# Rows of an expert moved by indirect DMA instead of by one-hot matmuls, in a two-layer encoder with routed experts

**Trace summary.** One profiled execution on the slowest core, in us unless ns is written; L12 is line 12 of the kernel. 1 busy time (PEld: TensorE's weight loads), 2 busy tenths in 40 slices (PEclk: granted clock), 3 DMA queues, 4 the chain that ended last, 5 costly groups with the idle time before them and its releaser, 6 DMA issues.

```text
span 1795.4 us, 25224 instructions
## 1 busy us (share of the span) xinstructions
PE 1767.0 (98%) x8748; PEld 1448.5 (81%) x8748; DVE 1385.9 (77%) x1256; ACT 1106.6 (62%) x922; POOL 50.6 (3%) x55
## 2 busy tenths in 40 slices
PE   9999999999999999999999999999999999999997
PEld 8987777888799877878878878878888788788786
DVE  6769855444576688688888888898888888988887
ACT  5575353443355644567767677677676777777675
POOL 2001110000000011200000000000000000000000
PEclk9999999999999999999999999999999999999999
DMA  9544455555445444489999999999899999999992
GB/s 334 167 163 161 145 174 186 187 183 191 145 141 183 153 153 156 149 288 362 336 355 350 340 343 365 324 363 362 318 354 362 321 371 332 342 361 338 355 359 88
DMA packets 207743, 478.46 MB, mean 266 GB/s; under 512 B 7936, under 2 KB 12160, under 8 KB 207568
## 3 DMA queue, kind: packets, MB, share of 16 engines
q1 hardware_dynamic: 206576, 474.10, 75.4%
q0 software_dynamic: 1120, 3.73, 0.7%
HBM read 476.75 MB, written 1.05 MB: 266 GB/s over the span
## 4 chain that ended last, share of the span: by engine, by line
PE 94%; issue 2%; DVE 2%; ACT 1%; DVEq 0%; ACTq 0%
PE PB L573 22%; PE PB L575 21%; PE PB L574 21%; PE MB L573 7%; PE MB L575 7%; PE MB L574 7%; PE PB L936 2%; PE MB L989 1%; PE MB L988 1%; PE MB L747 1%; PE PB L596 1%; DVE w_lo L1407 1%; PE MB L723 0%; ACT w_hi L1060 0%; DVE act L1823 0%
## 5 line engine op out<-in xcount | busy, mean ns | idle before, releaser
L1407 DVE TENSOR_TENSOR w_lo<-raw,w_hi 128x2048 fp32r<-128x2048 f32 x455 | 1024.2, 2270 | 258.5 <-ACT w_hi L1060 255.9
L1060 ACT ACTIVATE w_hi<-raw 128x2048 fp32r<-128x2048 f32 x455 | 863.8, 1901 | 237.6 <-PE PB L575 188.6
L573 PE MATMUL PB<-w_hi,e_hi 128*128 128x512 f32 x896 | 356.8, 398 | 2.8 <-DVE w_lo L1407 2.8
L574 PE MATMUL PB<-w_lo,e_hi 128*128 128x512 f32 x896 | 354.5, 396 | 0.0
L575 PE MATMUL PB<-w_hi,e_lo 128*128 128x512 f32 x896 | 354.3, 395 | 0.0
L573 PE MATMUL PB<-w_hi,hT_hi 128*128 128x512 f32 (+2 forms) x608 | 233.1, 383 | 2.7 <-issue 2.7
L575 PE MATMUL PB<-w_hi,hT_lo 128*128 128x512 f32 (+2 forms) x608 | 229.7, 378 | 0.0
L574 PE MATMUL PB<-w_lo,hT_hi 128*128 128x512 f32 (+2 forms) x608 | 229.4, 377 | 0.0
L573 PE MATMUL MB<-w_hi,aT_hi 128*128 128x512 f32 x560 | 226.5, 404 | 1.6 <-DVE aT_lo L1411 1.6
L575 PE MATMUL MB<-w_hi,aT_lo 128*128 128x512 f32 x560 | 221.0, 395 | 0.0
L574 PE MATMUL MB<-w_lo,aT_hi 128*128 128x512 f32 x560 | 220.9, 395 | 0.0
(11 more groups left out here) (298 smaller groups left out, 1641.4 us busy)
## 6 DMA issues: line engine op xcount, KB each, us to landing
raw<-in_moe_w_gate SPq DMA_DIRECT2D x112, 1024.0 KB, 6.9
raw<-in_moe_w_up SPq DMA_DIRECT2D x112, 1024.0 KB, 6.2
raw<-in_moe_w_down SPq DMA_DIRECT2D x112, 1024.0 KB, 6.3
raw<-in_w_in SPq DMA_DIRECT2D x50, 1024.0 KB, 5.1
raw<-in_ffn_w_gate SPq DMA_DIRECT2D x14, 1024.0 KB, 5.0
raw<-in_ffn_w_up SPq DMA_DIRECT2D x14, 1024.0 KB, 5.0
raw<-in_ffn_w_down SPq DMA_DIRECT2D x14, 1024.0 KB, 4.9
raw<-in_w_branch SPq DMA_DIRECT2D x8, 1024.0 KB, 4.9
```

The costliest lines, as they stand in the source:

```text
L573: pe.matmul(out, lhs[0], rhs[0], start=first, stop=False)
L574: pe.matmul(out, lhs[0], rhs[1], start=False, stop=False)
L1060: act_e.activation(w_hi[slot_of(u)][:, 0:n], raw[u % RAW][:, 0:n], ACT.Copy).then_inc(hi_made, 1)
L1407: v.tensor_tensor(w_lo[slot_of(u)][:, 0:n], raw[u % RAW][:, 0:n], w_hi[slot_of(u)][:, 0:n].bitcast(F32), ALU.subtract).then_inc(lo_made, 1)
```

**Old kernel.**

| | before |
|---|---|
| time, median of 3 runs | 1802.63 us (1798.23 to 1803.63) |
| profiled execution: time / span | 1797.16 us / 1795.4 us |
| TensorE matmul busy | 1767.0 us (98%) |
| TensorE weight load busy | 1448.5 us (81%) |
| VectorE busy | 1385.9 us (77%) |
| ScalarE busy | 1106.6 us (62%) |
| GpSimd busy | 50.6 us (3%) |
| chain that ended last | 94% TensorE, 2% issue, 2% VectorE, 1% ScalarE |
| memory read / written | 476.75 MB / 1.05 MB, 266 GB/s over the span |
| first / last gather matmul | 754.4 / 1772.2 us |
| TensorE's granted clock | 0.996 |

**Reference program.**

```python
def swiglu(h, w_gate, w_up, w_down):
    return (jax.nn.silu(h @ w_gate) * (h @ w_up)) @ w_down

def moe_ffn(h, router, w_gate, w_up, w_down):
    logits = (h @ router).astype(jnp.float32)
    top_val, top_idx = lax.top_k(logits, TOP_K)          # TOP_K = 2
    top_w = jax.nn.softmax(top_val, axis=-1)
    gate = jnp.einsum("bske,bsk->bse", jax.nn.one_hot(top_idx, N_EXPERTS, dtype=jnp.float32), top_w)
    out = jnp.zeros(h.shape, jnp.float32)
    for e in range(N_EXPERTS):
        out = out + gate[..., e:e + 1] * swiglu(h, w_gate[e], w_up[e], w_down[e]).astype(jnp.float32)
    return out.astype(h.dtype)
```

**Change tried.** The normed tokens are stored in a memory buffer `h_rows`; the rows of jobs after the first are fetched from it by an indirect DMA of GpSimd into `e_nat`, and turned by eight transposes (`turn_rows`). The result of a job is stored by an indirect DMA in `y_rows`, of two rows a token, one for its first and one for its second expert, which is zeroed ahead. During the last job `y_rows` is read back and GpSimd weights and adds it to `x`. The last job stands apart behind the loop and still goes through the one-hot `scatter`. The row numbers come from the same small matmul as the rows' scale, with two more columns. Beside this, half of the router's matmuls come earlier, a chunk's first transposes come inside the next product, the first steps of the dense part's last product begin before its last piece is ready, the exponents of the gates are taken in ScalarE with a scale, the dummy matmuls that keep TensorE busy are placed and counted otherwise, and the last norm and the stores are divided among engines and halves.

```diff
-WARM_START, WARM_X, WARM_PLACES, WARM_SLOTS, WARM_END = 16, 2, 6, 4, 12
+WARM_START, WARM_X, WARM_ADDED, WARM_SPLIT, WARM_PLACES, WARM_SLOTS, WARM_END = 16, 2, 3, 5, 7, 5, 12
...
+    parts["token"] = np.stack([i, i + P], 1).astype(np.float32)
+    parts["row"] = parts["token"] - 2 * SEQ
...
-                    pool.memset(pickT[:, :].bitcast(F32), 0.0).then_inc(pickT_made, 1)
-                    pool.memset(y_hi[:, :].bitcast(F32), 0.0)
-                    pool.memset(y_lo[:, :].bitcast(F32), 0.0).then_inc(y_lo_made, 1)
+                    pool.memset(row_of[:, :, 2 * NE:], 0.0).then_inc(y_taken, 1)
+                    pool.tensor_copy(r_parts[:, :, 2], T["token"])
+                    pool.memset(y_hi[:, :].bitcast(F32), 0.0).then_inc(y_zeroed, 1)
+                    pool.wait_ge(dve_step, base[("choose", 1, 0)][2] + STAGE_SHAPES["choose"][2])
+                    for t in range(NT):
+                        to = row_of[:, t, 0:2 * NE].rearrange("p (r e) -> p r e", r=2)
+                        second = hot[:, 1, t, :].unsqueeze(1).broadcast_to([P, 2, NE])
+                        pool.tensor_scalar(to, second, float(SEQ), T["row"][:, t:t + 1], ALU.mult, ALU.add
+                                           ).then_inc(ids_made, 1)
+                    pool.wait_ge(ids_made, 2)
+                    pool.tensor_copy(r_parts[:, :, 3], row_of[:, :, 0]).then_inc(ids_made, 1)
                     pool.wait_ge(gained, 4)
+                    for t in range(NT):
+                        pool.dma_start(h_rows[t * P:(t + 1) * P, :], nat[:, t, :]).then_inc(h_stored, 16)
+                    pool.wait_ge(y_zeroed, 1)
+                    for n in range(4):
+                        pool.dma_start(y_rows[n * P:(n + 1) * P, :], y_hi[:, :].bitcast(F32)).then_inc(y_landed, 16)
                     gains(A["final_norm_g"])
+                    pool.wait_ge(dve_step, base[("passes", 1, 0)][2] + STAGE_SHAPES["passes"][2])
+                    last_job = pool.value_load(jobs[0:1, 0:1], min_val=NE - 1, max_val=2 * NE - 1)
+                    pool.wait_ge(h_stored, 32)
+                    pool.wait_ge(h_lo_made, 4)
+                    with pool.Fori(0, last_job) as job:
+                        pool.wait_ge(read_at_made, job + 1)
+                        pool.sem_inc(waited, 1)
+                        pool.indirect_dma_start(e_nat, None, h_rows[:, :],
+                                                bass.IndirectOffsetOnAxis(ap=read_at[:, :], axis=0)
+                                                ).then_inc(e_landed, 16)
+                        pool.wait_ge(write_at_made, job + 1)
+                        pool.sem_inc(waited, 1)
+                        pool.wait_ge(y_taken, job + 2)
+                        pool.sem_inc(waited, 1)
+                        pool.indirect_dma_start(y_rows[:, :], bass.IndirectOffsetOnAxis(ap=write_at[:, :], axis=0),
+                                                y_nat, None, bounds_check=2 * SEQ - 1, oob_is_err=False
+                                                ).then_inc(y_landed, 16)
+                    pool.wait_ge(y_landed, last_job * 16 + 64)
+                    pool.sem_inc(waited, 1)
+                    y_in = (nat[:, 0, :], nat[:, 1, :], sig[:, 1, :], nat[:, 0, :])
+                    def bring(n):
+                        pool.dma_start(y_in[n], y_rows[n * P:(n + 1) * P, :]).then_inc(y_back, 16)
+                    for n in range(3):
+                        bring(n)
+                    pool.wait_ge(dve_step, base[("gates", 1, 0)][2] + STAGE_SHAPES["gates"][2])
+                    for i in range(8):
+                        n, c = divmod(i, 2)
+                        t = n % 2
+                        cs = slice(c * 512, (c + 1) * 512)
+                        if i == 0:
+                            pool.wait_ge(y_back, 48)
+                        if i == 2:
+                            pool.wait_ge(y_added, 2)
+                            bring(3)
+                        if i == 6:
+                            pool.wait_ge(y_back, 64)
+                        pool.wait_ge(unit_used, last_job * N_FFN + (MOE0 + Y_ADD + 3 * i))
+                        pool.sem_inc(waited, 1)
+                        part = y_in[n][:, cs]
+                        pool.tensor_scalar(part, part, weight[:, n // 2, t:t + 1], None, ALU.mult).then_inc(y_scaled, 1)
+                        pool.wait_ge(y_scaled, i + 1)
+                        if n > 1:
+                            pool.wait_ge(y_added, i - 3)
+                        pool.tensor_tensor(x[:, t, cs], x[:, t, cs], part, ALU.add).then_inc(y_added, 1)
...
+            def turn_rows(job):
+
+                pe.wait_ge(e_landed, job * 16)
+                for k in range(KC):
+                    last = pe.transpose(MB[2 + k // 4][:, (k % 4) * P:(k % 4 + 1) * P],
+                                        e_nat[:, k * P:(k + 1) * P], ident)
+                    if k % 4 == 3:
+                        last.then_inc(gathered, 1)
...
-            n_pass = pe.value_load(passes[0:1, 0:1], min_val=1, max_val=2)
-            with pe.Fori(0, n_pass) as ps:
-                with pe.Fori(0, NE) as e:
-                    job = ps * NE + e
-                    src = (e_hi, e_lo)
-                    wide(MOE0, job * NF, 0, src, 1, None, job)
-                    wide(MOE0 + 2, job * NF, 2, src, 1)
-                    scatter(job)
-                    turn_act(NF + job * NF, 1)
-                    ffn_loop(MOE0, job * NF, NF + job * NF, src, 1)
-                    pe.wait_ge(moe_added, job * 4 + 4)
-                    gather(job + 1)
+            last_job = pe.value_load(jobs[0:1, 0:1], min_val=NE - 1, max_val=2 * NE - 1)
+            def expert(job, final):
+                src = (e_hi, e_lo)
+                def ids():
+                    pe.wait_ge(picked, job + 2)
                     gather_r()
-                    turn_back(job + 1)
-                    down(MOE0 + 40, job * NF, NF + job * NF + (NF - 1), 1, True)
+                wide(MOE0, job * NF, 0, src, 1, None, job)
+                wide(MOE0 + 2, job * NF, 2, src, 1)
+                ffn_loop(MOE0, job * NF, NF + job * NF, src, 1, lambda: pe.wait_ge(y_taken, job + 1), None if final else ids)
+                if final:
+                    turn_back()
+                else:
+                    turn_rows(job + 1)
+                down(MOE0 + 40, job * NF, NF + job * NF + (NF - 1), 1, True)
+            with pe.Fori(0, last_job) as job:
+                expert(job, False)
+            expert(last_job, True)
             keep_warm(PB[0], WARM_END)
-            scatter(n_pass * NE)
+            scatter()
...
+            def store_y(job):
+                act_e.wait_ge(y_landed, job * 16 + 64)
                 for c in range(2):
-                    last = act_e.activation(y_hi[:, c * 512:(c + 1) * 512], MB[c][:, :], ACT.Copy)
-                last.then_inc(y_hi_made, 1)
-            def take_back(n):
-                act_e.wait_ge(back_turned, n)
+                    last = act_e.activation(y_nat[:, c * 512:(c + 1) * 512], MB[c][:, :], ACT.Copy)
+                last.then_inc(y_taken, 1)
+            act_e.wait_ge(h_stored, 32)
+            with act_e.Fori(0, last_job) as job:
+                act_e.wait_ge(r_e_made, job + 1)
+                ffn_points(MOE0, job * NF, NF + job * NF, 1, lambda: take_gathered(job + 1))
+                store_y(job)
...
+            def set_write_at(job):
+                dve.wait_ge(y_landed, job * 16 + 64)
+                v.tensor_scalar(write_at[:, :], PB[1][:, 3:4], float(2 * SEQ), None, ALU.add).then_inc(write_at_made, 1)
+            with dve.Fori(0, last_job) as job:
+                def second():
+                    dve.wait_ge(gathered, job * 2 + 2)
+                    dve.wait_ge(r_gathered, job + 1)
+                    set_write_at(job)
+                    v.tensor_copy(r_parts[:, :, 3], row_of[:, :, bass.ds(job + 1, 1)].rearrange("p t o -> p (t o)"))
+                    pick_next(job + 1)
+                def third():
+                    dve.wait_ge(r_gathered, job + 2)
+                    v.tensor_copy(read_at[:, :], PB[1][:, 2:3]).then_inc(read_at_made, 1)
+                dve.wait_ge(r_e_made, job + 1)
+                ffn_points(MOE0, job * NF, NF + job * NF, 1, second, third, lambda: take_gathered(job + 1))
...
+            def pick_rows():
+                one_hot(pick_back, last_job + 1).then_inc(back_picked, 1)
+
+            job = last_job
+            dve.wait_ge(r_e_made, job + 1)
+            ffn_points(MOE0, job * NF, NF + job * NF, 1, pick_rows, None, None, True)
...
-                    for k in range(KC):
-                        if k == 2:
-                            turn_last(1)
-                        h_ready(3, k)
-                        for t in range(NT):
-                            ts = slice(t * P, (t + 1) * P)
-                            o = PB[0][:, t * 2 * NE:(t + 1) * 2 * NE]
```

(181 more changed lines are left out.)

133 lines of the change are left out of this document (45 added, 88 removed).

**Forecast.** The prediction took DMA at 362 GB/s to bound the experts after the change: 352 + 8 MB take 995 us instead of about 1020, a gain near 25 us, hence 1777 us, range 1762 to 1793.

**Outcome.** Run time went down by 2.8%.

| | before | after |
|---|---|---|
| time, median | 1802.26 us (4 runs, 1798.23 to 1803.63) | 1751.34 us (4 runs, 1750.35 to 1752.16) |
| ratio | | 0.9721, 95% interval 0.9706 to 0.9737 |
| profiled execution: time / span | 1797.16 / 1795.4 us | 1750.88 / 1749.1 us |
| mean granted clock of the profiled execution | 0.996 | 0.998 |
| TensorE busy | 1767.0 us | 1727.0 us |

The kernel is 50.9 us faster, 2.8%. The two profiled executions are 46.3 us apart: that of before was 5.1 us faster than the median of its kernel, that of after 0.5 us.

A forecast was written before the change was run, and what follows sets the result against it.

The forecast's parts named there:

- Steps off TensorE: Over the experts: gathers less row transposes 22 us, scatters in the loop 15, one-hot turns 1; 38 us off TensorE.
- The pace passes from TensorE to DMA: Over the experts: transfers limit at 362 GB/s, 995 us for a stage of about 1020, a gain near 25 us.
- the 361 GB/s that 5 us less per expert would take: Each expert's 44.0 MB of weights, coming at 347 GB/s before, would need 361 with 5 us less per expert.
- Added traffic: Row fetches, results, token store, zeroing and reading back: about 10 MB, 28 us at 362 GB/s, partly where queues are idle.
- the 1 us for the end: At the kernel's end: the half-wise last norm and stores may give 1 us more.
- called this part even: In the router: its new order gives about as much as the added dummy matmuls take.
- The way to the other side: Over the experts: indirect transfers disturb weights or GpSimd's additions slow VectorE, eating the gain; about 1810 us; slower: chance 0.05.

**Why the direction was right and the size was not.**

**What sets the measured outcome.** The kernel became 50.9 us faster because TensorE, which is busy over the experts but for 4 us before and 3 us after, has 39.4 us fewer matmul steps there: 46.0 us of gather, scatter, small matmuls and turns against 6.6 us. The direct sign is the reverse experiment: with 52.3 us of dummy matmul steps put back on TensorE and every indirect transfer kept, the kernel took 1801.84 us, 50.5 us more than without them. (This is also the time before the change, by chance, since the dummies are 12.9 us more than the change had taken away.) The other 11.5 of the 50.9 us come from smaller parts, told below.

**Steps off TensorE: right.** The prediction priced eight gathers less seven sets of transposes, eight scatters and the turns at 38 us, by steps from one start to the next and not by recorded durations. The timelines show 39.4 us.

**"The pace passes from TensorE to DMA": this is the step that failed.** The prediction took 362 GB/s, what the queues moved at a DMA share of 1.00, for the limit of the transfers, and so kept 25 of the 38 us. There is no limit there. After the change the experts' stretch moves 368 GB/s with TensorE without a gap until the last expert; with each fetch of rows made four times it moves 382 GB/s in the same time, 1750.73 us; and with one of three products left out of the experts it moves 394 GB/s, where ScalarE at last waits 118.8 us for weights. So the limit in this kernel is near 394, and the 361 GB/s that 5 us less per expert would take stood 8% below it. A DMA share near 1 says that packets were in flight: a piece of 1 MB takes 7.3 us from issue to landing and TensorE uses one every 2.9 us, so two or three are under way at any time. It isn't the share of the bandwidth that is used. The signs of it were in the profile of before, where one of the 40 slices has 371 GB/s and where ScalarE, which takes up the weights first, waits for no piece of the experts' weights. The Trainium skill (HBM Reference, Specifications (TRN2)) puts a core's share at about 358 GB/s with its neighbour streaming too, and a core that streams alone well above it, at about 425. By that rule there was room here with one core running. The traces agree that 358 is no limit (368, 382 and 394 GB/s); 425 was not reached in any run.

**Added traffic: sized about right, and free.** The prediction counted about 10 MB. The queues moved 10.8 MB more, and the page's figures for memory read and written grew by 12.6 MB. With each fetch of rows made four times, 11 MB on top of it, the time stayed the same (1750.73 us).

**What was priced too low.** Had the sum stopped at TensorE's steps and the 1 us for the end, it would have come to 1763 us, 12 us above the measurement. The steps themselves were 1.4 us more than priced, and three things fill the rest.

- The granted clock, about 5 us. In most timed runs of before TensorE seems to fall to its lower level behind the router and to stay there into the first expert. None of these runs was traced; the sign is their mean clock. Those of 1800.53 us and up have 0.991 to 0.994, the three fastest whose clock is known (1798.07, 1798.46 and 1799.51 us) 0.995 or 0.996, and after the change all runs have 0.997 or 0.998. The long fall itself was traced where the kernel before ran with most of its gather and scatter left out, at a mean clock of 0.992: the clock was 0.50 (1.2 GHz) for 20.5 us, with TensorE recorded busy, and it fell at 749 us, among the last of 32 router matmuls of 16 columns with short waits between them. With the router's order and its dummy matmuls alone undone, the changed kernel took 1756.87 us, 5.5 us more, at 0.992 to 0.993. The prediction had called this part even. The profiled execution of before was a lucky one, 5 us faster than the median, and its trace has two falls of only 3.4 us.
- The early parts and the tail, 2.9 and 1.9 us in the traces, against 1 us in the prediction. The early gain is made in layer 0's dense part: from its first transposes to those of the next layer it takes 252.9 us before and 249.3 us in each of five profiles of the changed kernel and its variants. Two waits of TensorE there are gone, 1.6 us ahead of the last product, whose first steps now begin before its last piece is ready, and 1.5 us for the first activation, whose transposes now stand inside the next product. That the router's order brings the experts' start forward is not shown: with it undone they started at 754.72 us, with it at 755.56.
- The start of the first expert, 2.2 us with the last expert's new waits taken off. A wait of 2.8 us for the low part of a piece is gone, and a fall of the clock right behind it (0.71 from 768 to 772 us) that cost some 1.5 us. It was no wait for a transfer: ScalarE had the exponents of the gates and two table loads ahead of the rounding of that piece (760.70 to 765.37 us), and after the change they are done before the first expert. It stayed away when the router's order alone was undone; moving the exponents back was not tried.

**The part that the prediction gave no price: where the transposes stand.** In the changed kernel the first transposes of an expert stand inside the next product. Put back ahead of it, they cost 7.8 us (1759.14 us), because TensorE waits 1.1 us for VectorE's activation in each expert, where the scatter had covered that time. Likewise, when only the gather's and scatter's matmuls were thinned out in the old kernel, it took 1785.67 us, 17.1 us less than before: some 32 us of steps were gone, and 15.8 us came back with TensorE's waits for VectorE. The full gain needs the removed work and the new order together.

**The way to the other side**, a slower kernel, was that indirect transfers disturb the weights, or that GpSimd's additions slow VectorE. Of the first there is no sign: no engine waits for the experts' weights after the change. The second does happen, and is small: the last expert costs 2.6 us of waits.

**What to carry to other kernels.**

Where one engine has no gap, add up its steps from start to start, and take off a bound by transfers only if some engine waits for a transfer; a DMA share of 1.00 was no bound here. To find the real bound, thin out the busy engine's work and read the GB/s at which a consumer begins to wait. Before taking work off the busy engine, list what it covered: each wait that was hidden behind it appears unless the consumer is moved too. Look at the clock of every timed run, not of the profiled one alone, since the one that is shown may have lost less to it than most.

**What the runs showed of the hardware that I had not expected.**

The DMA share goes past 1: 1.01 at 368 GB/s, 1.02 at 382 and 1.04 at 394.

A dummy matmul on plain float32 of 128 columns is recorded as two matmuls and takes 0.22 us (5.36 us for 24), twice the 0.11 us of a 128-column step of the gather, whose operands are rounded.

GpSimd's additions go with longer work of VectorE beside them. The timeline of VectorE after the change, ahead of the additions, at the first of them, and in the one later chunk that has none:

```profile
1629.64 4.59 DVE L1545 TENSOR_TENSOR w_lo<-raw,w_hi 128x2048 fp32r<-128x2048 f32 x2 [0.69 <-ACT w_hi L1181]
...
1647.11 5.60 DVE L1545 TENSOR_TENSOR w_lo<-raw,w_hi 128x2048 fp32r<-128x2048 f32 x2 [1.17 <-ACT w_hi L1181]
...
1719.50 4.49 DVE L1545 TENSOR_TENSOR w_lo<-raw,w_hi 128x2048 fp32r<-128x2048 f32 x2 [1.16 <-ACT w_hi L1181]
```

And that of GpSimd:

```profile
1644.60 2.78 POOL L633 TENSOR_SCALAR nat<-nat,weight 128x512 f32<-128x512 f32 x1 [21.20 <-PE PB L654]
1647.46 3.09 POOL L637 TENSOR_TENSOR x_sb<-x_sb,nat 128x512 f32<-128x512 f32 x1
```

A pair of low parts takes 5.60 us instead of 4.59. It does so in the four chunks in which TensorE then waits 0.7 us; in the chunk without additions it takes 4.49 us and TensorE doesn't wait. The additions were not left out in any run. The Trainium skill (SBUF — State Buffer, SBUF: two separate sides) says that the two engines take a shared pair of ports in turns, each for its whole instruction, where VectorE reads two inputs and GpSimd reads as well. Both have that form here, and the trace agrees that VectorE is delayed: 1.0 us for a pair.
